# First input tiles split in halves over two DMA queues, and more raw buffers in the memory of the split x

### What is the reference?

```python
h = rms_norm(x, g_mix); proj = h @ w_in            # q, k, v of 8 + 8 heads, forget logits, 2 gates
y_sb = stick_breaking_attention(q_sb, k_sb, v_sb) @ w_o_sb
y_fx = forgetting_attention(rms_norm(q_fx, g_q), rms_norm(k_fx, g_k), v_fx, log_f) @ w_o_fox
x = x + (sigmoid(g_A) * y_sb + sigmoid(g_B) * y_fx) @ w_out
u = causal_depthwise_conv(rms_norm(x, g_ffn) @ w_up, conv_w, conv_b)   # width 3, 2 * 2816 channels
x = x + (silu(u[..., :2816]) * u[..., 2816:]) @ w_down
```

### Which lines change?

Three things. At the start, x0 and w0 come in halves and the first tiles are shared out: ScalarE issues x0 in two halves, the first half of x1 and x2, SyncE the eight columns of gains, w0 in two halves, the second half of x1, and all that follows; the other columns, the matrices, masks and pad are issued behind the first ten tiles. The first halves are split and multiplied as soon as they are there. The accumulation tile by tile now covers seven token tiles, and the column sums of x squared move ahead of the last of the eight steps. Later, the memory of the split x, placed at a multiple of 64 bytes and free after the last keys, becomes ten raw buffers and three pairs of buffers for split weights; the two late raw buffers from before stay, and down weights take whichever split buffer came free first.

```diff
@@ -40,7 +40,7 @@
 OWN0 = S - T
 PAIRS = H // 2
 W = 1024
-RAWS, LATE_RAWS, RING = 6, 2, 3
+RAWS, RING = 6, 3
 WARM = 20
 SB, FX = 0, 1
 UNITS = 2 * (H + 1)
@@ -48,6 +48,9 @@
 HALO_AT = 72
 RELU_HEADS = H - 2
 DOWN_LAG, TAIL_LEAD = 4, 8
+X_RAWS = 10
+SPARE = 16
+X_PAIRS = KT - X_RAWS // 2
 CG_MIX, CG_FFN, CB_GATE = 0, KT, 2 * KT
@@ -92,6 +95,7 @@
 ITEMS += [("w", w) for w in range(4, NW)]
 ITEM_OF_W = {n: i for i, (kind, n) in enumerate(ITEMS) if kind == "w"}
 ITEM_OF_X = {n: i for i, (kind, n) in enumerate(ITEMS) if kind == "x"}
+FIRST_X, FIRST_W, SECOND_X, THIRD_X = ITEM_OF_X[0], ITEM_OF_W[0], ITEM_OF_X[1], ITEM_OF_X[2]
 def whole(w):
@@ -99,31 +103,28 @@
     return ORDER[w][0] in ("q", "gate", "branch", "out", "up")
...
-    n = SPLIT.index(w)
-    if n >= FIRST_DOWN:
-        late = (n - FIRST_DOWN) % (KT + RING)
-        return ("ring", (FIRST_DOWN + late - RING - 2) % RING) if late < RING else ("x", late - RING)
-    if RING <= n < RING + 2:
-        return ("keys", n - RING)
-    return ("ring", n if n < RING else (n - RING - 2) % RING)
+HOME, HOME_FREE = {}, {}
+_free = [(None, ("ring", j)) for j in range(RING)] + [(None, ("keys", j)) for j in range(2)]
+for _w in (w for w in range(WIDX["branch", 0]) if not whole(w)):
+    HOME_FREE[_w], HOME[_w] = _free.pop(0)
+    if HOME[_w][0] == "ring":
+        _free.append((_w, HOME[_w]))
+_free += [(WIDX["k", 2 * PAIRS - 1], ("late", j)) for j in range(X_PAIRS)]
+for _w in (w for w in range(WIDX["branch", 0], NW) if not whole(w)):
+    _free.sort()
+    HOME_FREE[_w], HOME[_w] = _free.pop(0)
+    _free.append((_w, HOME[_w]))
...
-PREV = [max([u for u in range(w) if slot_of(u) and slot_of(u) == slot_of(w)], default=None) for w in range(NW)]
...
+FORGET_RINGS = [HOME[w][1] for w in FORGET_W]
+LATE_RAW = {}
+LATE_RAW.update({ITEM_OF_W[WIDX["gate", 11]] + j: (RAWS + j, WIDX["k", 2 * PAIRS - 1] + 1) for j in range(X_RAWS)})
+LATE_RAW[ITEM_OF_W[WIDX["up", 0, 0]]] = (RAWS + X_RAWS, WIDX["out", 0])
+LATE_RAW[ITEM_OF_W[WIDX["up", 0, 0]] + RAWS + X_RAWS + 1] = (RAWS + X_RAWS + 1, WIDX["up", 0, 0])
 LOAN_ITEM, LOAN_END = ITEM_OF_W[WIDX["v", FX, 0]], ITEM_OF_W[WIDX["gate", 14]]
 RAW, _free = [], list(range(RAWS))
 for _i in range(len(ITEMS)):
@@ -131,8 +132,8 @@
...
         _free.insert(0, LOAN)
-    if _i in LATE_ITEM:
-        _free.insert(0, RAWS + LATE_ITEM.index(_i))
+    if _i in LATE_RAW:
+        _free.insert(0, LATE_RAW[_i][0])
     RAW.append(_free.pop(0))
@@ -176,7 +177,6 @@
         ring_h = [sb(f"ring_h{j}", [P, ring_wide[j]], F32R) for j in range(RING)]
         ring_l = [sb(f"ring_l{j}", [P, ring_wide[j]], F32R) for j in range(RING)]
         x_scaled = sb("own_x_scaled", [P, KT, T])
-        xhl = sb("x_split", [P, KT, 2, S], F32R)
         v_t = sb("v_split", [P, TB * H * 2 * HD], F32R)
         v = v_t[:].rearrange("p (t h s d) -> p t h s d", t=TB, h=H, s=2)
         kk = sb("k_split", [P, 4, S], F32R)
@@ -233,7 +233,12 @@
         f_z, f_ln, f_log, f_sum1, f_sum2, f_pad = (o_t[:, f_at[n]:f_at[n + 1]] for n in range(6))
         f_cum, f_pad = o_t[0:TB * H, 4 * T:4 * T + P], f_pad[0:TB * H, :]
         tri = prob_buf[2][:, 0:P]
-        raw += [o_t[:, 0:W], cum_t[:, 0:W]]
+        sb("spare", [P, SPARE])
+        with nc.sbuf_tensor("x_split", [P, KT, 2, S], F32R) as xhl:
+            pass
+        raw += [sb(f"raw_x{j}", [P, W])[:] for j in range(X_RAWS)] + [o_t[:, 0:W], cum_t[:, 0:W]]
+        late_h = [sb(f"late_h{j}", [P, W], F32R) for j in range(X_PAIRS)]
+        late_l = [sb(f"late_l{j}", [P, W], F32R) for j in range(X_PAIRS)]
         x_own = prob_t[:, 0:KT * T].rearrange("p (k t) -> p k t", k=KT)
         x2 = prob_t[:, KT * T:2 * KT * T].rearrange("p (k t) -> p k t", k=KT)
@@ -256,8 +261,10 @@
         trio = [t[:].rearrange("p (b n) -> p b n", b=2) for t in (pj, sc[0], sc[1])]
...
-        raw_in = [sem(f"raw_in{j}") for j in range(RAWS + LATE_RAWS)]
+        raw_in = [sem(f"raw_in{j}") for j in range(RAWS + X_RAWS + 2)]
         w_high, low_v, low_g, w_used = sem("w_high"), sem("low_v"), sem("low_g"), sem("w_used")
+        gain_in, first_x_in, first_x_high, first_x_low = sem("gain_in"), sem("first_x_in"), sem("first_x_high"), sem("first_x_low")
+        first_w_in, first_w_high, first_w_low, second_x_in = sem("first_w_in"), sem("first_w_high"), sem("first_w_low"), sem("second_x_in")
@@ -292,16 +299,16 @@
...
-            kind, j = slot_of(w)
+            kind, j = HOME[w]
             if kind == "ring":
                 return ring_h[j][:, 0:W], ring_l[j][:, 0:W]
             if kind == "keys":
                 return kk[:, 2 * j, :], kk[:, 2 * j + 1, :]
-            return xhl[:, j, 0, :], xhl[:, j, 1, :]
+            return late_h[j][:], late_l[j][:]
@@ -373,22 +380,27 @@
...
+                elif i in LATE_RAW:
+                    sp.wait_ge(w_used, LATE_RAW[i][1])
                 if i == LOAN_END:
                     sp.wait_ge(score_free, SB_HALO + H)
                 kind, n = ITEMS[i]
                 sp.dma_start(raw[RAW[i]], xt[n] if kind == "x" else wall[n]).then_inc(raw_in[RAW[i]], 16)
-            sp.dma_start(cols[:], cols_in).then_inc(cols_sem, 16)
-            for i in range(3):
+            first = raw[RAW[FIRST_W]]
+            sp.dma_start(cols[:, 0:KT], cols_in[:, 0:KT]).then_inc(gain_in, 16)
+            sp.dma_start(first[:, 0:HALF], wall[0][:, 0:HALF]).then_inc(first_w_in, 16)
+            sp.dma_start(first[:, HALF:W], wall[0][:, HALF:W]).then_inc(raw_in[RAW[FIRST_W]], 16)
+            sp.dma_start(raw[RAW[SECOND_X]][:, HALF:W], xt[1][:, HALF:W]).then_inc(raw_in[RAW[SECOND_X]], 16)
+            for i in range(THIRD_X + 1, RAWS + 4):
                 load(i)
+            sp.dma_start(cols[:, KT:NCOLS], cols_in[:, KT:NCOLS]).then_inc(cols_sem, 16)
             sp.dma_start(mats[:], mats_in[:, 0:2, :]).then_inc(mats_sem, 16)
             sp.dma_start(stage_t[:, 0:2 * P].rearrange("p (a b) -> p a b", a=2), mats_in[:, 2:4, :]).then_inc(masks_sem, 16)
             sp.dma_start(hmask[:], hmask_in).then_inc(masks_sem, 16)
             sp.dma_start(f_pad, pad_in).then_inc(pad_sem, 16)
-            for i in range(3, len(ITEMS)):
+            for i in range(RAWS + 4, len(ITEMS)):
                 load(i)
@@ -638,28 +651,31 @@
             pe.wait_ge(ones_set, 1)
             for n in range(WARM):
                 pe.matmul(pv[:, 0:P], ones[:], ones[:], start=True, stop=True)
-            pe.wait_ge(w_high, 2)
-            for part in range(3):
-                if part == 1:
-                    pe.wait_ge(*low_done(ITEM_OF_X[0]))
-                elif part == 2:
-                    split_ready(pe, 0)
-                for t in range(6):
-                    pe.matmul(v_bank[t], xhl[:, 0, part % 2, t * P:(t + 1) * P], parts(0)[part // 2][:, 0:HALF], start=part == 0, stop=False)
+            pe.wait_ge(first_x_high, 1)
+            pe.wait_ge(first_w_high, 1)
+            for ts, last in ((range(4), False), (range(4, TB - 1), True)):
+                for part in range(3):
+                    if last:
+                        pe.wait_ge(*low_done(FIRST_X))
+                    elif part == 1:
+                        pe.wait_ge(first_x_low, 1)
+                    elif part == 2:
+                        pe.wait_ge(first_w_low, 1)
+                    for t in ts:
+                        pe.matmul(v_bank[t], xhl[:, 0, part % 2, t * P:(t + 1) * P], parts(0)[part // 2][:, 0:HALF], start=part == 0, stop=False)
             for kt in range(1, KT):
+                if kt == KT - 1:
+                    pe.wait_ge(sq_added, KT - 1)
+                    for t in range(TB):
+                        mm = pe.matmul(pv[:, t:t + 1], prob_buf[2][:, t * P:(t + 1) * P], ones[:, 0:1], start=True, stop=True)
+                    mm.then_inc(col_summed, 1)
                 pe.wait_ge(*low_done(ITEM_OF_X[kt]))
                 split_ready(pe, kt // 2)
-                for t in range(6):
+                for t in range(TB - 1):
                     mm = v_sb(t, [kt])
                     if kt == KT - 1:
                         mm.then_inc(v_done, 1)
-            pe.wait_ge(sq_added, KT - 1)
-            pe.wait_ge(ones_set, 1)
-            for t in range(TB):
-                mm = pe.matmul(pv[:, t:t + 1], prob_buf[2][:, t * P:(t + 1) * P], ones[:, 0:1], start=True, stop=True)
-            mm.then_inc(col_summed, 1)
-            v_sb(6, range(KT)).then_inc(v_done, 1)
@@ -905,21 +921,22 @@
                     act.wait_ge(raw_in[RAW[i]], 16 * RAW_FILLS[i])
                     kind, w = ITEMS[i]
                     t = raw[RAW[i]]
+                    part = slice(HALF if i in (FIRST_X, FIRST_W) else 0, W)
                     if kind == "x":
-                        act.activation(xhl[:, w, 0, :], t, ACT.Copy, scale=cols[:, CG_MIX + w:CG_MIX + w + 1]).then_inc(w_high, 1)
+                        act.activation(xhl[:, w, 0, part], t[:, part], ACT.Copy, scale=cols[:, CG_MIX + w:CG_MIX + w + 1]).then_inc(w_high, 1)
                     else:
```

(70 more changed lines are left out.)

### What did one profiled run look like?

One profiled execution on the slowest core, in us unless ns is written; L12 is line 12 of the kernel. 1 busy time (PEld: TensorE's weight loads), 2 busy tenths in 40 slices (PEclk: granted clock), 3 DMA queues, 4 the chain that ended last, 5 costly groups with the idle time before them and its releaser, 6 DMA issues.

```text
span 456.4 us, 7622 instructions; the slowest of 8 cores (453.8 to 456.4 us)
## 1 busy us (share of the span) xinstructions
PE 447.7 (98%) x2970; PEld 399.6 (88%) x2970; DVE 271.0 (59%) x503; ACT 241.1 (53%) x414; POOL 23.8 (5%) x36
## 2 busy tenths in 40 slices
PE   6999999999999999999999999999999999999996
PEld 6788888888888897999888888998999999999994
DVE  2592435579787968334374765763233775666685
ACT  4690453989879757223444636454043644544463
POOL 0000002022020620000000000000000000000000
PEclk9899999999999999999999999999999999999999
DMA  7883022310211210142044251665999999999981
GB/s 208 264 262 135 1 94 104 126 47 0 93 35 58 93 47 1 48 141 93 1 143 134 96 182 58 227 188 157 306 305 329 316 311 306 325 324 310 315 293 47
DMA packets 21883, 74.46 MB, mean 163 GB/s; under 512 B 2360, under 2 KB 3912, under 8 KB 21848
## 3 DMA queue, kind: packets, MB, share of 16 engines
q1 hardware_dynamic: 19408, 68.88, 46.8%
q10 hardware_dynamic: 2440, 5.09, 3.5%
HBM read 73.41 MB, written 0.56 MB: 162 GB/s over the span
## 4 chain that ended last, share of the span: by engine, by line
PE 88%; DMA 5%; ACT 2%; DVE 2%; POOL 2%; issue 1%; SPq 0%; DVEq 0%; ACTq 0%
PE project L448 16%; PE scores L448 13%; PE project L476 6%; PE project L477 6%; PE project L478 6%; PE turn_and_values L864 5%; PE project L453 4%; PE project L454 4%; PE project L455 3%; DMA raw<-in_wall 3%; PE turn_and_values L564 3%; PE scores L550 3%; PE scores L453 2%; PE scores L454 2%; PE scores L455 2%; PE turn_and_values L530 2%
## 5 line engine op out<-in xcount | busy, mean ns | idle before, releaser
L476 PE MATMUL project<-x_split,ring_h 128*128 128x512 f32 x112 | 45.9, 410 | 0.0
L478 PE MATMUL project<-x_split,ring_l 128*128 128x512 f32 x112 | 44.0, 393 | 0.0
L477 PE MATMUL project<-x_split,ring_h 128*128 128x512 f32 x112 | 44.0, 393 | 0.0
L448 PEld LDWEIGHTS project<-own_x_scaled,raw 128*128 128x128 f32 x336 | 39.4, 190 | 3.0 <-DVE prob L1470 1.7
L448 PE MATMUL project<-own_x_scaled,raw 128*128 128x130 f32 x336 | 40.9, 276 | 0.0
L448 PEld LDWEIGHTS scores<-token_scale,raw 128*128 128x128 f32 x336 | 39.2, 190 | 0.7
L448 PE MATMUL scores<-token_scale,raw 128*128 128x130 f32 x336 | 39.7, 274 | 0.0
L1261 ACT ACTIVATE prob<-stage,cols 128x128 f32<-128x128 f32 x44 | 19.3, 486 | 28.9 <-DVE stage L1679 28.9
L453 PE MATMUL project<-ring_h,x_split 128*128 128x256 f32 (+2 forms) x112 | 33.8, 302 | 0.2 <-POOL ring_l L430 0.2
L454 PE MATMUL project<-ring_l,x_split 128*128 128x256 f32 (+2 forms) x112 | 33.3, 298 | 0.0
L455 PE MATMUL project<-ring_h,x_split 128*128 128x256 f32 (+2 forms) x112 | 33.3, 297 | 0.0
(11 more groups left out here) (257 smaller groups left out, 1006.3 us busy)
## 6 DMA issues: line engine op xcount, KB each, us to landing
raw<-in_wall SPq DMA_DIRECT2D x105, 512.0 KB, 5.9
attn_out<-in_wall SPq DMA_DIRECT2D x9, 512.0 KB, 6.5
raw<-in_xt SPq DMA_DIRECT2D x8, 512.0 KB, 7.0
cum<-in_wall SPq DMA_DIRECT2D x8, 512.0 KB, 6.4
raw<-neg_cum_forget ACTq DMA_DIRECT2D x4, 512.0 KB, 4.9
cum<-neg_cum_forget ACTq DMA_DIRECT2D x4, 512.0 KB, 5.3
prob<-in_xt ACTq DMA_DIRECT2D x1, 520.0 KB, 4.7
out<-attn_out ACTq DMA_DIRECT2D x1, 256.0 KB, 2.1
```

Source lines behind the costliest of these rows:

```text
L448: mm = pe.matmul(o[:, 0:T], raw[RAW[i]][:, kt * P:(kt + 1) * P], moving[:, kt, :], start=kt == first, stop=kt == last)
L476: pe.matmul(pjb[c], hi[:, kt, :], xh, start=kt == 0, stop=False)
L477: pe.matmul(pjb[c], hi[:, kt, :], xl, start=False, stop=False)
L478: mm = pe.matmul(pjb[c], lo[:, kt, :], xh, start=False, stop=kt == KT - 1)
```

### How fast was the old version?

| What | Value |
|---|---|
| time, median of 3 runs (range) | 459.42 us (459.0 to 460.12) |
| the profiled execution: its own time | 458.25 us |
| its span, slowest core (core 1) | 456.4 us |
| spans of cores 0 to 7 | 454.2, 456.4, 454.4, 454.8, 454.5, 456.0, 455.9, 453.8 us |
| mean granted TensorE clock, cores 0 to 7 | 1.000, 0.996, 1.000, 0.999, 1.000, 0.996, 1.000, 0.999 |
| PE / PEld busy | 447.7 us (98%) / 399.6 us (88%) |
| DVE / ACT / POOL busy | 271.0 (59%) / 241.1 (53%) / 23.8 us (5%) |
| HBM read | 73.41 MB |

### What did the forecast say?

TensorE was taken to bound the kernel almost throughout. Core 1 gains 4.0 us at the start, core 0 about 1 and then sets the time, 3 us less for the slowest core; raw buffers 0.3 at most: 456.5 us, range 455.0 to 458.5.

### What happened to the run time?

The edit saved 0.55% of the run time.

The changed kernel takes 457.03 us (median of 6 runs, 455.71 to 485.52), the kernel before 459.77 us beside it. The ratio is 0.9945, 95% interval 0.9918 to 0.9972: 2.5 us less, between 1.3 and 3.8. The ratio leaves out disturbed runs; the 485.52 us is one of them.

The account below looks back on a forecast made before the run.

Parts of the forecast that it names:

- Time can be won only where TensorE stands still or runs at a lower clock, and that is the start.: Whole kernel: TensorE busy 447.7 of 456.4 us, so gains were sought at the start.
- The term: Late in the kernel: ten raw buffers let weights run ahead; TensorE waits 0.3 us there, worth 0.3 us at most.
- the start had 4.0 us on core 1: Start of core 1: 2.3 us from an earlier first product plus 1.7 us from the clock staying up.
- The first product 2.3 us earlier: Start of core 1: halves on two queues let the first product start near 7.7 us.
- No new starvation: Accumulation by tile: seven tiles per x tile give transfers more time, so no new starvation expected.
- the clock stays up: Start of core 1: almost no gap, so the clock most likely stays up; about 1.7 us lost to it before.
- the bytes before the first product: Start: 0.5 MB instead of 1.2 MB must arrive; at 315 GB/s about 2.1 us earlier.
- the time per step: Accumulation by tile: 21 products per step instead of 18, giving the transfers more time.
- then sets the time: Core 0, span 454.2 us, gains about 1 us and sets the time: 453.2 to 453.5 against 456.4 us.
- the slowest core's 4 us: Core 1 should gain 4.0 us at the start; the kernel's slowest core only 3 us.

Follow-up runs that it names:

- the second kernel with x2 on the other queue: The changed kernel with the split x's memory used for split weights alone, no raw buffers from it; 457.87 us, ratio 0.9984 (0.9966 to 1.0003) to the kernel before.

### Why was the prediction right in the time and wrong in the sum?

**The main cause.** The kernel is faster because down weights are no longer late at the end and, by about as much, because the start is shorter; the new place of the split x costs a part of it. The gain that every core has in the traces is the one at the end: with ten more raw buffers the last down weights are there in time, and the stretch from the first down product to the last takes 92.3 us instead of 93.2 to 95.6, 1.5 us less on average. With the memory part alone, and the start as before, it is 92.3 us, and the kernel takes 0.9977 of the time before (0.9961 to 0.9994); without raw buffers in that memory, all else as changed, it is 93.7 us again (ratio 0.9984, 0.9966 to 1.0003).

The second gain is the new start. The sums of x squared begin at 56.26, 57.40 and 56.97 us (means of eight cores) in three kernels with the old start, and at 56.07 and 55.42 us in two with the new one: about 1.1 us earlier on average, 1.6 us on the latest core (58.5 against 56.9, the same kernels). The new place of the split x takes 0.5 us back. Together that is -1.5 - 1.1 + 0.5 = -2.1 us on an average core.

Over the runs behind the ratios the average core took 453.6 us against 455.1, 1.5 us less, and the slowest core 454.8 against 457.4, 2.6 us less, near the 2.5 us (1.3 to 3.8) of the measured ratio. The ratios alone agree with this order but do not secure it: the memory with the ten buffers, beside the new place alone (0.9977 and 1.0017), is worth 1.8 us, the new start with that memory serving split weights alone (0.9984 and 1.0017) 1.5 us, each with an uncertainty of about 1 us. What the halves, the two queues, the seventh token tile and the earlier column sums each bring to the start was not tried apart.

**"Time can be won only where TensorE stands still or runs at a lower clock, and that is the start."** The first half held. The second is the step that failed: TensorE stood still at the end as well, 1.25 and 0.41 us on core 0 and 1.83 us on core 5, before the last down products. The prediction looked for waits on a transfer, found 0.3 us, and priced the raw buffers at that. But the late transfer stopped TensorE at third hand: it held up the split of a weight, the split stood ahead of the activation on VectorE, and the wait was booked to VectorE. The term was 0.3 us at most; it measured 1.5 us. The place of the split x was no term at all, and cost 0.5 us; the start had 4.0 us on core 1 and brought 0.25 us there, 1.1 us on average.

**The first product 2.3 us earlier.** Right on core 1: 7.51 instead of 9.93 us, with no gap behind the warm-up. On average over the cores it is 1.2 us (8.14 instead of 9.38), and on cores 0 and 7 the first product came later, at 8.88 and 9.03 us instead of 8.27 and 8.76. Those two lie within what the old start shows from one execution to the next: with the split x moved and nothing else, they had it at 8.88 and 9.96 us.

**"No new starvation", and the clock stays up.** Wrong, and this ate most of the start's gain. x1 came later on most cores: on core 0 ScalarE began its split at 12.00 us, 9.73 before. TensorE waited up to 1.9 us for it, and on cores 1 and 6 the granted clock fell (0.83 from 10 to 20 us; before 0.83 on core 1 and 1.00 on core 6). Over the runs behind the ratios the mean clock of a core lay under 0.998 as often as before, in 9 of 40 core spans against 38 of 176. So core 1 reached the row sums only 0.25 us earlier, not 4.0. The prediction reckoned the bytes before the first product and the time per step, but not which bytes share the engines with x1: x2, a whole tile, went out on the second queue at the same time. With only x2 moved behind x1 on the first queue, the kernel takes 454.97 us, ratio 0.9914 (0.9894 to 0.9934); the second half of x1 lands 7.8 us after its issue instead of 9.7, the wait for x1 or w1 is 0.6 us at most, the row sums begin at 54.2 to 55.1 us, and no core's clock falls. The Trainium skill, page "DMA: Bandwidth & Descriptors", section "Queues, rings and completion order", says that each engine takes turns between the queues for which it has work; the later landing of x1 with x2 on the other queue agrees.

**Core 0 "then sets the time".** The prediction rightly did not credit the slowest core's 4 us to the kernel, but it took the wrong core for the next one. Core 5 had a span of 456.0 us before and waited only 1.0 us for the first product, so by the prediction's own reckoning about 455.0 us would have been left on it, 1.4 us less than 456.4 and not 3. What made core 5 long was the end, 95.57 us, which the sum had at nothing for it: in the changed kernel its end takes 92.31 us and its span is 453.2 us. The start was put too high, the end too low and the place of the split x at nothing, and these misses nearly cancelled: that the total came within 0.5 us is luck.

**What was not in the sum.** Placing the split x elsewhere costs 0.5 us between the row sums and the residual product, 282.35 instead of 281.82 us. With the place alone changed in the kernel before, the middle is 282.35 us too, and the 384 key products that read it take 91.2 us instead of 90.4. A wait of TensorE of 0.2 to 0.3 us for a split weight, which every core has before near 154 us, is gone with the new place and gives part of the 0.8 us back.

### What carries over to other kernels?

A wait booked to an engine may be a late transfer at second or third hand: where transfers run at a share of 0.98, look at what each in-order engine does just before the last products, not only at the waits that name a transfer. When first tiles are spread over two queues, the order of need holds only within a queue; a tile that is needed third and issued on the second queue delays the one needed second. A gap of 2 to 3 us ahead of matmuls can cost more than its length, since the lower clock may follow it (2.7 us and, from the clock, by estimate another 1.7, for 5 us at a clock of 0.66, on core 1 before; core 6 waited 3.0 us there and kept the full clock), so closing gaps on the worst core is worth more than the mean shows: with x2 behind x1 the average core took 2.7 us less than before, the slowest 4.3 us.

### What did the runs show of the hardware?

- The place of a matmul's moving operand can have a price. 384 products of 128x512 with the split x took 90.4 us at byte 54976 of the partition and 91.2 us at byte 163648, 2 ns each (addresses as the program allocates them), in all five kernels with the new place. Both addresses are multiples of 64. What was allocated behind the split x moved too, so that its own address does it is likely but not shown, and why was not tried.
- Nothing else in the middle moved: from the residual product to the first down product all six kernels take 19.83 us, and once no down weight is late the end takes 92.27 to 92.31 us on every core. What varies from core to core is the start, and before also the end.
- Rows of 2 KB were not what kept x1 late: with x2 out of the way the same halves let ScalarE begin x1 at 9.2 to 10.7 us instead of 11.0 to 12.4 (10.3 to 12.4 in the second kernel with x2 on the other queue).
